# A hybrid attention layer on one core: fewer and larger DMAs, low parts on GpSimd, and SiLU on ScalarE

## The chip, the core and the metric

The kernel runs on one core of a Trainium2 chip. The metric is the device time of one execution, in microseconds (us). Before the change three executions took 2777.48 to 2780.52 us, with a median of 2779.14 us.

The core has a matrix engine (TensorE, PE in the profile; its weight loads are PEld), VectorE (DVE), ScalarE (ACT), GpSimd (POOL) and SyncE (SP), which here only issues DMAs. Each engine runs its own instructions in order; semaphores tie them together. An instruction that waits holds all that stand behind it on its engine, DMA issues included.

## The reference

One layer with D = 2048 over 2048 tokens in float32:

```python
h = rmsnorm(x, ln_gain)
q_a, k_a, v_a, g_a, b_c, c_c, x_c, g_c, q_m, g_m = split(h @ w_in)
o_a = swa_sink_attention(...)     # 16 heads of 64, 2 kv heads, chunks of 64 with 128 keys,
                                  # query/key norm, relative bias, a sink per head
o_c = b_c * causal_dwconv3(c_c * x_c)           # 512 channels
o_m = memory_cross_attention(...) # 4 heads of 128 over 256 memory tokens
mixed = concat([silu(g_a) * o_a, silu(g_c) * o_c, silu(g_m) * o_m])
out = x + mixed @ w_out
```

## The kernel before

Every float32 product is made of three multiplications of rounded parts: an operand is split into a high part (ScalarE copies it to fp32r) and a low part (the operand less its high part), and TensorE adds high*high, high*low and low*high. So each weight tile costs TensorE three passes, ScalarE one copy (line 765) and GpSimd one subtraction (`low`, line 655).

The work runs in slots. A slot is one piece of weights of 512 KB in a ring of four (`raw`), cut in two halves of 512 columns, and 24 multiplications of 128x512 (the KV slots have 48 of half that width). SyncE issues the load of slot n (`weights`, line 540) once the low parts of the slot four before it are made; ScalarE makes the high parts two slots ahead of TensorE, GpSimd the low parts behind it. So SyncE stands some five or six slots ahead of TensorE, and a position of its program is named by the slot whose weights it loads.

1. Sixteen slots project the 256 memory tokens; beside them the first 512 tokens are normalised and turned.
2. Four groups of 512 tokens, 52 slots each: KV in slots 0 to 3, query blocks QA0 (4 to 11), QA1 (12 to 19) and QM (20 to 27), then the conv's C, X and B (28 to 51). Written by hand into these slots is all other work of the group, in dictionaries at the head of the file that say at which slot an engine does what:
   - A query block is copied from the banks to `early` and squared (ScalarE), its means are summed (VectorE, `query_means`), the roots are taken (GpSimd, `rsqrt`, a power), the block is scaled (VectorE, `scale_queries`) and turned in 32x32 blocks into `ungated` (VectorE, `turn_queries`). SyncE then moves it to its place in `early` with four DMAs from SBUF to SBUF (`move_queries`, line 555), at its positions 20, 32 and 37. Scores begin at slot 17 for QA0, 33 for QA1, 34 for QM.
   - 24 attention units, one at each second slot from 17, from slot 33 at each: scores (TensorE), softmax (VectorE and ScalarE), a turn of the probabilities by VectorE and four DMAs by SyncE (`move_probs`, line 548), high part `pt_hi` (ScalarE, line 995), low part `pt_lo` (VectorE, line 1381), and three slots after the scores the values product (TensorE, line 1900).
   - The next group's x: four tiles of 128 tokens are loaded to `xt` by ScalarE's queue (`x_load`, line 776), squared, scaled, flipped (VectorE, line 1276), multiplied with the gain (VectorE, line 1286) and stored to `h_rows` in DRAM with four DMAs each (`h_store`, line 808). Later ScalarE issues four loads of 1 MB, in pieces of 512 bytes (`h_load`, line 814), and in slots 46 to 51 and 0 and 1 of the next group h is split: high part by ScalarE (line 891), low part by VectorE (`h_low`, line 1291), 16 of each. KV slot s of the next group needs parts 4s to 4s + 3.
   - Sums and differences of the gates' and the output's weights are made by GpSimd (`t_sum`) from `stage`, eight pieces a group, and stored to `w_sums`.
3. Eight pairs of 28 slots: gate columns and output columns with seven products in place of eight (a Strassen-like scheme, `PRODUCTS`). The pairs r = 0, 1, 4, 5 make gates, the others the output. VectorE makes the sums of the tokens' side (`a_sum`), their low parts (`a_low`, line 1592), the tiles of S2 (`s2_tiles`) and adds banks to results (`combine`). In a gated pair ScalarE takes tanh of half the gate (`gate_tanh`, line 1154), VectorE makes (tanh + 1) * gate (line 1632 for block c11, line 1648 for the others), and GpSimd multiplies this with the mixed rows (`mix`, line 724). The factor 0.5 of SiLU sits in the copies of the attention results and of the conv result. Products of a pair after two gated ones need these rows: A11 the first pair's, S2 and A12 the second's; the last block, c12, has tanh at slot 1 of the next pair, the gate at 5, the multiplication at 5 and 6.

## Time and profile before

| | |
|---|---|
| median of three executions | 2779.14 us |
| the profiled execution | 2779.99 us |
| its span in the profile | 2778.2 us |
| PE busy | 2631.3 us, 95% |
| DVE busy | 1855.8 us, 67% |
| ACT busy | 1258.1 us, 45% |
| POOL busy | 1741.5 us, 63% |
| DMA | 479.70 MB, mean 173 GB/s |

Busy time is the time in which an engine executes; register, semaphore and DMA-issuing instructions are not counted. A window's row gives the busy time of each engine in a stretch, the granted clock of TensorE as a share of full speed, the share of the DMA engines and GB/s. A bracket behind a row of the timeline is the idle time of that engine just before and what ended it.

### The profile page before, as it was taken

What the parts mean: (1) busy time and instruction counts of PE and PEld (TensorE: products, weight loads), DVE (VectorE), ACT (ScalarE), POOL (GpSimd) and SP (SyncE); (2) the same over time, 40 slices, a digit from 0 to 9 for tenths busy, and PEclk for the clock granted to TensorE, in tenths of its full rate; (3) what the DMA queues carried; (4) which work ended last, traced back from release to release, by engine and by line L of the source; (5) the groups of instructions that cost most, each with busy time, mean ns of one, the idle gap of its engine ahead of it and who ended that gap; (6) DMA issues with size and microseconds to landing.
All of it is one profiled execution on the core that took longest, in us unless ns stands there. A gap on an engine that the chain in (4) does not pass through costs nothing.

```text
span 2778.2 us, 33924 instructions
## 1 busy us (share of the span) xinstructions
PE 2631.3 (95%) x12092; PEld 2151.6 (77%) x12092; DVE 1855.8 (67%) x2324; ACT 1258.1 (45%) x2660; POOL 1741.5 (63%) x1190
## 2 busy tenths in 40 slices
PE   7999899998999989999899999999999999999999
PEld 6877678776777768777687778777888878877887
DVE  4347576376764666646666786887677786797667
ACT  6344353454443545434453445443444444443443
POOL 6577444775547755387554567766667567666766
PEclk9999999999999999999999999999999999999999
DMA  8566756666556666656668633247445633324444
GB/s 252 157 202 188 232 151 200 226 201 203 171 183 225 198 183 197 203 186 217 179 203 258 222 92 96 87 141 223 152 144 167 219 91 99 91 91 144 159 129 144
DMA packets 329613, 479.70 MB, mean 173 GB/s; under 512 B 19094, under 2 KB 135908, under 8 KB 326884
## 3 DMA queue, kind: packets, MB, share of 16 engines
q1 hardware_dynamic: 191412, 278.28, 33.7%
q10 hardware_dynamic: 138032, 199.25, 21.6%
q8 instruction: 97, 1.59, 0.2%
q14 instruction: 72, 0.59, 0.1%
HBM read 355.03 MB, written 84.67 MB: 158 GB/s over the span
## 4 chain that ended last, share of the span: by engine, by line
PE 52%; DVE 20%; issue 8%; ACT 7%; POOL 5%; DMA 4%; SPq 3%; ACTq 1%; DVEq 0%; POOLq 0%
PE acc L1729 6%; PE acc L1730 6%; PE acc L1731 6%; PE acc L1801 5%; PE acc L1803 5%; PE acc L1805 5%; POOL w_lo L655 3%; DMA probs_t<-blocks_t 3%; DVE a_lo L1592 3%; SPq L548 2%; DVE blocks_t L1458 2%; ACT probs L984 2%; PE ps_s L1801 2%; DVE s_sum L1587 2%; PE ps_o L1801 1%
## 5 line engine op out<-in xcount | busy, mean ns | idle before, releaser
L655 POOL TENSOR_TENSOR w_lo<-raw,w_hi 128x512 fp32r<-128x512 f32 x896 | 1307.8, 1475 | 949.1 <-ACT w_hi L765 947.2
L765 ACT ACTIVATE w_hi<-raw 128x512 fp32r<-128x512 f32 x896 | 544.5, 627 | 808.7 <-PE acc L1731 267.0
L1729 PE MATMUL acc<-w_hi,h_hi 128*128 128x512 f32 (+1 forms) x1024 | 377.9, 369 | 12.6 <-POOL w_lo L655 12.5
L1731 PE MATMUL acc<-w_hi,h_lo 128*128 128x512 f32 (+1 forms) x1024 | 372.9, 364 | 0.0
L1730 PE MATMUL acc<-w_lo,h_hi 128*128 128x512 f32 (+1 forms) x1024 | 372.7, 364 | 0.0
L1729 PE MATMUL acc<-h_hi,w_hi 128*128 128x512 f32 x768 | 319.6, 416 | 7.8 <-DVE early L1507 5.7
L1730 PE MATMUL acc<-h_lo,w_hi 128*128 128x512 f32 x768 | 306.1, 399 | 0.0
L1731 PE MATMUL acc<-h_hi,w_lo 128*128 128x512 f32 x768 | 305.6, 398 | 0.0
L1592 DVE TENSOR_TENSOR a_lo<-s_sum,a_hi 128x512 fp32r<-128x512 f32 x192 | 216.9, 1162 | 33.8 <-ACT a_hi L1080 29.5
L1729 PEld LDWEIGHTS acc<-w_hi,h_hi 128*128 128x128 f32 x1024 | 194.1, 190 | 52.8 <-POOL w_lo L655 21.2
L1731 PEld LDWEIGHTS acc<-w_hi,h_lo 128*128 128x128 f32 x1024 | 193.9, 189 | 30.8
L1730 PEld LDWEIGHTS acc<-w_lo,h_hi 128*128 128x128 f32 x1024 | 194.2, 190 | 28.8
L1080 ACT ACTIVATE a_hi<-s_sum 128x512 fp32r<-128x512 f32 x192 | 117.7, 629 | 172.1 <-DVE s_sum L1587 167.1
L1729 PEld LDWEIGHTS acc<-h_hi,w_hi 128*128 128x128 f32 x768 | 149.6, 195 | 45.6 <-POOL w_lo L655 9.0
L1801 PE MATMUL acc<-a_hi,w_hi 128*128 128x512 f32 x448 | 176.3, 394 | 7.8 <-issue 4.2
L1801 PE MATMUL acc<-w_hi,a_hi 128*128 128x512 f32 x448 | 175.0, 391 | 4.6 <-DVE a_lo L1592 4.4
L1803 PE MATMUL acc<-a_lo,w_hi 128*128 128x512 f32 x448 | 175.6, 392 | 0.0
L1805 PE MATMUL acc<-a_hi,w_lo 128*128 128x512 f32 x448 | 175.5, 392 | 0.0
L1803 PE MATMUL acc<-w_lo,a_hi 128*128 128x512 f32 x448 | 174.3, 389 | 0.0
L1805 PE MATMUL acc<-w_hi,a_lo 128*128 128x512 f32 x448 | 174.3, 389 | 0.0
L1731 PEld LDWEIGHTS acc<-h_hi,w_lo 128*128 128x128 f32 x768 | 148.2, 193 | 33.1
L1730 PEld LDWEIGHTS acc<-h_lo,w_hi 128*128 128x128 f32 x768 | 149.0, 194 | 30.6
(278 smaller groups left out, 5456.0 us busy)
## 6 DMA issues: line engine op xcount, KB each, us to landing
raw<-in_w_in SPq DMA_DIRECT2D x256, 512.0 KB, 4.3
raw<-w_sums SPq DMA_DIRECT2D x128, 512.0 KB, 3.7
w_sums<-stage ACTq DMA_DIRECT2D x32, 1024.0 KB, 5.4
probs_t<-blocks_t SPq DMA_DIRECT2D x384, 64.0 KB, 2.2
raw<-in_w_out SPq DMA_DIRECT2D x48, 512.0 KB, 3.6
early<-h_rows ACTq DMA_DIRECT2D x17, 1024.0 KB, 7.8
xt<-in_x ACTq DMA_DIRECT2D x16, 1024.0 KB, 8.6
stage<-in_w_in ACTq DMA_DIRECT2D x32, 512.0 KB, 4.7
```

The costliest lines, as they stand in the source:

```text
L548: sp.dma_start(probs_t[:, u % 2, i, :], blocks_t[32 * i:32 * i + 32, u % 2, :, :]).then_inc(moved[u % 2], 16)
L655: nc.gpsimd.tensor_tensor(w_lo[:, at, :], raw[:, slot_mod, HALF * half:HALF * half + HALF], w_hi[:, at, :].bitcast(F32), ALU.subtract).the ...
L765: nc.scalar.activation(w_hi[:, 2 * (slot_mod % 2) + half, :], raw[:, slot_mod, HALF * half:HALF * half + HALF], ACT.Copy).then_inc(hi_read ...
L984: e = nc.scalar.activation(s, s, ACT.Exp, bias=shift[:, p:p + 1], accum_out=total[:, p:p + 1])
L1080: nc.scalar.activation(in_32s(a_parts(j, h)[0]), a_source(j, h), ACT.Copy).then_inc(a_hi_ready, 1)
L1592: nc.vector.tensor_tensor(in_32s(lo), a_source(j, h), in_32s(hi.bitcast(F32)), ALU.subtract).then_inc(a_lo_ready, 1)
L1729: nc.tensor.matmul(dst, st[0], mv[0], start=first, stop=False)
L1730: nc.tensor.matmul(dst, st[0], mv[1], start=False, stop=False)
L1731: return nc.tensor.matmul(dst, st[1], mv[0], start=False, stop=last)
L1801: nc.tensor.matmul(banks[t][:, :], st[0], mv[0], start=first, stop=False, skip_group_check=True)
L1803: nc.tensor.matmul(banks[t][:, :], st[0], mv[1], start=False, stop=False, skip_group_check=True)
L1805: last = nc.tensor.matmul(banks[t][:, :], st[1], mv[0], start=False, stop=s == 3 and h == 1, skip_group_check=True)
```

## The change

- `h_rows` has another layout, and an x tile is stored with one DMA of 128 rows of 8 KB instead of four DMAs. The loads from it still have pieces of 512 bytes.
- A turned query block goes to a DRAM tensor `q_rows` with one DMA, at SyncE's positions 19, 32 and 37, and comes back with one, at 20, 33 and 38, after a wait for the store.
- One h load a group goes from ScalarE to SyncE, at the first KV positions of the next group; of the last group's eight loads five are issued by SyncE.
- `h_low` runs on GpSimd, in slots 47 to 51, 0 and 1, with other splits of the 16 parts.
- The first root of the first query block is taken ahead of the slot's weight low parts, the second behind; blocks are scaled and turned in the same two parts.
- The weight sums have other slots; conv blocks 1 and 2 are both at slot 48, block 3 at 49.
- ScalarE computes SiLU directly, from the bank or in place; VectorE's gate steps are gone, GpSimd multiplies at once. Block c12 has SiLU at slot 1 and the multiplication at slots 2 and 3 of the next pair; c22 is multiplied as three and one tile at 21 and 22. The factors 0.5 are gone.
- The first residual load of an output pair is at slot 2 instead of 6; product A12's first tiles wait for fewer mixed rows.

```diff
-RSQRT_AT = {12: ((0, 0), (0, 1)), 20: ((1, 0),), 21: ((1, 1),), 28: ((2, 0),)}
-SCALE_AT = {13: 0, 22: 1, 29: 2}
-Q_TURN_AT = {13: (0, 0, 4), 24: (1, 0, 1), 26: (1, 3, 4), 30: (2, 0, 2)}
+RSQRT_FIRST_AT = {12: (0, 0)}
+RSQRT_AT = {12: (0, 1), 20: (1, 0), 21: (1, 1), 28: (2, 0)}
+SCALE_AT = {12: ((0, 0),), 13: ((0, 1),), 22: ((1, 0), (1, 1)), 29: ((2, 0),)}
+Q_TURN_AT = {12: (0, 0, 2), 13: (0, 2, 4), 24: (1, 0, 1), 26: (1, 3, 4), 30: (2, 0, 2)}
-Q_MOVE_AT = {20: 0, 32: 1, 37: 2}
+Q_STORE_AT = {19: 0, 32: 1, 37: 2}
+Q_LOAD_AT = {20: 0, 33: 1, 38: 2}
-CONV_AT = {46: 0, 48: 1, 49: 2, 50: 3}
+CONV_AT = {46: (0,), 48: (1, 2), 49: (3,)}
-TANH_AT = {12: "c11", 21: "c22", 25: "c21"}
-GATE_AT = {21: "c22", 26: "c21"}
-MIX_AT = {13: ("c11", 0, 2), 14: ("c11", 2, 4), 21: ("c22", 0, 2), 22: ("c22", 2, 4),
+SILU_AT = {12: "c11", 21: "c22", 25: "c21"}
+MIX_AT = {13: ("c11", 0, 2), 14: ("c11", 2, 4), 21: ("c22", 0, 3), 22: ("c22", 3, 4),
-LAST_TANH_AT, LAST_GATE_AT, LAST_MIX_AT = 1, 5, {5: (0, 2), 6: (2, 4)}
+LAST_SILU_AT, LAST_MIX_AT = 1, {2: (0, 2), 3: (2, 4)}
-H_LOAD_AT = {35: (0, 1), 48: (2,), 49: (3,)}
-H_SPLIT_AT = {46: (0, 1), 47: (2, 3), 48: (4, 5), 49: (6, 7), 51: (8, 9)}
-H_SPLIT_NEXT = {0: (10, 11, 12, 13), 1: (14, 15)}
-TOP_LOAD_AT = {35: (0,), 48: (1,), 49: (3,), 50: (2,)}
-LOW_LOAD_AT = {46: 0, 48: 1, 50: 2, 52: 3}
+H_LOAD_AT = {35: 0, 38: 1, 49: 3}
+H_LOAD_POS = {1: 2}
+H_SPLIT_AT = {47: (0, 1), 48: (2, 3, 4), 49: (5, 6, 7), 50: (8, 9), 51: (10, 11)}
+H_SPLIT_NEXT = {0: (12, 13), 1: (14, 15)}
+TOP_LOAD_AT = {35: 0, 49: 3, 50: 2}
+LAST_LOAD_POS = {51: ("low", 0), 53: ("top", 1), 54: ("low", 1), 56: ("low", 2), 57: ("low", 3)}
-T_LOAD_AT = {7: 0, 12: 1, 17: 2, 22: 3, 28: 4, 33: 5, 38: 6, 43: 7}
-T_SUM_AT = {s + d: (n, 2 * (d - 1)) for s, n in T_LOAD_AT.items() for d in (1, 2)}
-T_STORE_AT = {s + 3: n for s, n in T_LOAD_AT.items()}
+T_LOAD_AT = {7: 0, 12: 1, 18: 2, 24: 3, 29: 4, 34: 5, 39: 6, 44: 7}
+T_SUM_AT = {8: (0, 0), 9: (0, 2), 14: (1, 0), 15: (1, 2), 19: (2, 0), 22: (2, 2), 25: (3, 0), 26: (3, 2),
+            30: (4, 0), 31: (4, 2), 35: (5, 0), 36: (5, 2), 40: (6, 0), 41: (6, 2), 45: (7, 0),
+            46: (7, 2)}
+T_STORE_AT = {10: 0, 16: 1, 23: 2, 27: 3, 32: 4, 37: 5, 42: 6, 47: 7}
...
+            def store_queries(g, kind):
                 sp.wait_ge(q_turned, g * 3 + kind + 1)
+                sp.wait_ge(q_in[kind], 16 * g)
+                sp.dma_start(q_rows[kind].rearrange("i (c j) x -> (i c) (j x)", j=4),
+                             flat(ungated, kind)).then_inc(q_out[kind], 16)
+            def load_queries(g, kind):
+                sp.wait_ge(q_out[kind], 16 * (g + 1))
+                sp.dma_start(flat(early, kind).rearrange("p (i x) -> p i x", i=4),
+                             q_rows[kind].rearrange("i p x -> p i x")).then_inc(q_in[kind], 16)
...
+            def h_low(g, k):
+                pool.wait_ge(x_hi, 8 + KT + g * KT + k + 1)
+                nc.gpsimd.tensor_tensor(in_32s(h_lo[:, k, :]), x_row(h_buffer(k // 4), k),
+                                        in_32s(h_hi[:, k, :].bitcast(F32)),
+                                        ALU.subtract).then_inc(x_free, 1)
...
                     if s in X_RSQRT_AT:
                         x_item(2 + TT + g * TT + X_RSQRT_AT[s])
+                    if s in RSQRT_FIRST_AT:
+                        query_root(g, *RSQRT_FIRST_AT[s])
                     low((s + 2) % 4, base + s + 2)
+                    if g:
+                        for k in H_SPLIT_NEXT.get(s, ()):
+                            h_low(g - 1, k)
+                    if g < GROUPS - 1:
+                        for k in H_SPLIT_AT.get(s, ()):
+                            h_low(g, k)
...
-                for i in range(4):
-                    act.dma_start(h_rows[(g + 1) % GROUPS, :, n, i, :, :].rearrange("p k a -> p (k a)"),
-                                  x_blocks[32 * i:32 * i + 32].rearrange("p (j x) -> p j x", j=4)
-                                  ).then_inc(h_stored, 16)
+                act.dma_start(h_rows[(g + 1) % GROUPS, 4 * n:4 * n + 4].rearrange(
+                    "i (c j) f -> (i c) (j f)", j=4), x_blocks).then_inc(h_stored, 16)
...
                     if block == "c11":
                         product_stands(act, r, 2, t)
-                        src = product_banks(r, 2)[t][:, :]
+                        nc.scalar.activation(stage[:, t, :], product_banks(r, 2)[t][:, :],
+                                             ACT.Silu).then_inc(silu_ready, 1)
                     else:
                         i = {"c22": 4, "c21": 5, "c12": 6}[block]
-                        act.wait_ge(sums_read, READS_A_PAIR * r + 4 * (i - 1) + t + 1)
-                        src = {"c22": u3, "c21": p1, "c12": u2}[block][:, t, :]
-                    nc.scalar.activation(stage[:, t, :], src, ACT.Tanh,
-                                         scale=0.5).then_inc(tanh_ready, 1)
+                        act.wait_ge(sums_read, reads_of(r) + reads_in(r, i) - 4 + t + 1)
+                        to = {"c22": u3, "c21": p1, "c12": u2}[block][:, t, :]
+                        nc.scalar.activation(to, to, ACT.Silu).then_inc(silu_ready, 1)
```

## Rows read from the trace of the kernel before

**Rows 1.** The page, part 1: busy us, share of the span, instructions.

```profile
PE 2631.3 (95%) x12092; PEld 2151.6 (77%) x12092; DVE 1855.8 (67%) x2324; ACT 1258.1 (45%) x2660; POOL 1741.5 (63%) x1190
```

**Rows 2.** Waits of all engines: us in total, times, longest.

```profile
PE ps_o L1900 <- DVE pt_lo L1381: 62.2, 23, 5.4
```

**Rows 3.** Windows: length, busy us of PE, PEld, DVE, ACT, POOL, clock, DMA.

```profile
522.00:537.00 15.00, 12.83 (x56) 9.97 (x55) 9.09 (x8) 2.30 (x4) 13.91 (x10) 1.00 0.85 236
228.00:250.00 22.00, 18.82 (x82) 13.89 (x81) 14.38 (x23) 12.03 (x27) 14.09 (x9) 0.92 0.70 225
587.00:609.00 22.00, 18.50 (x87) 13.95 (x87) 12.95 (x21) 12.25 (x26) 13.51 (x10) 1.00 0.76 247
630.00:650.00 20.00, 15.37 (x67) 12.02 (x66) 16.61 (x23) 4.33 (x16) 10.46 (x7) 0.91 0.57 158
292.00:312.00 20.00, 15.63 (x72) 12.13 (x69) 7.19 (x16) 7.25 (x23) 7.70 (x6) 0.91 0.73 205
650.00:670.00 20.00, 14.61 (x60) 11.42 (x59) 7.90 (x16) 7.75 (x24) 7.98 (x6) 0.83 0.73 199
400.00:440.00 40.00, 33.50 (x152) 27.64 (x152) 33.75 (x52) 16.27 (x41) 14.19 (x10) 0.87 0.57 160
758.00:798.00 40.00, 31.98 (x152) 26.27 (x151) 34.30 (x51) 17.10 (x42) 14.83 (x10) 0.91 0.56 163
1480.00:1530.00 50.00, 43.43 (x189) 35.37 (x188) 29.57 (x46) 16.45 (x33) 19.02 (x14) 0.93 0.95 284
1595.00:1655.00 60.00, 57.03 (x243) 46.17 (x242) 49.95 (x50) 25.89 (x46) 38.81 (x26) 0.97 0.33 96
1855.00:1883.00 28.00, 21.98 (x86) 17.36 (x85) 18.85 (x20) 8.02 (x15) 18.13 (x13) 0.88 0.63 190
2013.00:2167.00 154.00, 153.53 (x676) 126.29 (x675) 114.64 (x112) 67.34 (x116) 100.27 (x69) 1.00 0.49 157
```

**Rows 4.** Timeline, second group, slots 11 to 17: start, us, what.

```profile
507.74 0.82 DVE L1353 TENSOR_SCALAR q_mean<-q_sq 128x32 f32<-128x32 f32 x1
510.99 5.76 POOL L662 TENSOR_TENSOR q_scale<-q_mean,minus_half 128x16 f32<-128x16 f32 x2
537.98 0.37 PE L1872 MATMUL ps_s<-keys,early 64*128 64x128 f32 x1
```

**Rows 5.** Timeline of ScalarE, second group, slots 25 and 26.

```profile
589.75 3.32 ACTq L808 DMA_DIRECT2D h_rows<-early  x4
593.83 1.15 ACT L765 ACTIVATE w_hi<-raw 128x512 fp32r<-128x512 f32 x2 [6.85 <-issue]
```

**Rows 6.** Timeline of SyncE and TensorE, second group, slots 32 to 34.

```profile
644.09 8.61 SPq L555 DMA_DIRECT2D early<-ungated  x4
659.62 0.80 PE L1900 MATMUL ps_o<-pt_hi,vals 128*128 128x512 f32 x1 [5.39 <-DVE pt_lo L1381]
```

**Rows 7.** Timeline of GpSimd and VectorE, second group, slots 49 and 50.

```profile
776.95 6.33 POOL L655 TENSOR_TENSOR w_lo<-raw,w_hi 128x512 fp32r<-128x512 f32 x4 [4.73 <-ACT w_hi L765]
780.53 3.31 DVE L1291 TENSOR_TENSOR h_lo<-xt,h_hi 128x512 fp32r<-128x512 f32 x2
```

**Rows 8.** Source view of line 1291: durations in ns, min/median/max.

```profile
L1291 DVE TENSOR_TENSOR h_lo<-early,h_hi x36: 677/692/1777, 392.5 to 1158.0; 128x512 fp32r<-128x512 f32 x36
```

**Rows 9.** Timeline of ScalarE, last group, slot 50.

```profile
1498.49 4.53 ACTq L814 DMA_DIRECT2D x_low<-h_rows  x1
```

**Rows 10.** Timelines: VectorE in pair 0, slot 21; GpSimd in pair 2, slot 7.

```profile
1633.01 4.68 DVE L1648 SCALAR_TENSOR_TENSOR u<-stage,u 128x512 f32<-128x512 f32 x4
1869.97 2.48 POOL L724 TENSOR_TENSOR half_top<-u,half_top 128x512 f32<-128x512 f32 x2
```

**Rows 11.** The page, part 6: DMA issues, KB each, median us to landing.

```profile
w_sums<-stage ACTq DMA_DIRECT2D x32, 1024.0 KB, 5.4
xt<-in_x ACTq DMA_DIRECT2D x16, 1024.0 KB, 8.6
```

**Rows 12.** Groups of ScalarE's instructions by line: busy us, mean ns.

```profile
L1018 ACT ACT_TABLE_LOAD x1 | 1.3, 1283 | 3.3 <-issue 3.3
```

More of the change, by code:

```diff
@@ L330, in program @@
         q_turned = sem("q_turned")
+        q_out = [sem(f"q_out{kind}") for kind in range(3)]
         q_in = [sem(f"q_in{kind}") for kind in range(3)]
@@ L361, in program @@
         conv_step = sem("conv_step")
[L362 to L363 removed]
+        silu_ready = sem("silu_ready")
         mixed = sem("mixed")
@@ L454, in buffer_free, with reads_of, reads_in @@
                 eng.wait_ge(stored[block], 16 * nth_pair(r - 1) + 16)
+        def reads_of(r):
+            return sum(READS_A_PAIR - 4 * gating(n) for n in range(r))
+        def reads_in(r, i):
+            return 4 * (i - (gating(r) and i > 2))
         def gated_rows(r, block):
@@ L1640, in combine @@
                                             addend[:, t, :], ALU.add).then_inc(sums_read, 1)
-            def gate(r, block):
-                gates = {"c22": u3, "c21": p1, "c12": u2}[block]
-                done = 16 * nth_pair(r) + MIXED_COUNT[block]
-                for t in range(TT):
-                    dve.wait_ge(tanh_ready, done + t + 1)
-                    nc.vector.scalar_tensor_tensor(
-                        out=gates[:, t, :], in0=stage[:, t, :], scalar=1.0, in1=gates[:, t, :],
-                        op0=ALU.add, op1=ALU.mult).then_inc(gated, 1)
             for g in range(GROUPS):
@@ L1682, in _ @@
                         query_means(g, MEAN_AT[s])
-                    if s in SCALE_AT:
-                        scale_queries(g, SCALE_AT[s])
+                    for kind, part in SCALE_AT.get(s, ()):
+                        scale_queries(g, kind, part)
                     if s in Q_TURN_AT:
```

223 lines of the change are left out of this document (98 added, 125 removed).

## The prediction

> **What bounds the kernel now.** I read the page's busy times first. The reader is to see that TensorE's multiplications are busy for 2631.3 of 2778.2 us, so the other engines matter only where they make it wait, and 147 us of such waiting is all there is [rows 1]. The second loss is its clock: where the granted clock of a window is under 1.00, TensorE ran in part at 1.2 instead of 2.4 GHz, and each us at the lower level costs half a us of work. So I price a stretch as (length - PE busy) + (1 - clock) x length. Then the waits: the largest one by far ends on VectorE's pt_lo, the low part of the probabilities, 62.2 us in 23 waits [rows 2]. Then windows around each wait, each as it stands in one of the four token groups (or of the gated pairs) and repeated in the others, and the timeline inside them, for what the late engine did instead. A gated or ungated product pair without a wait is the measure: 676 multiplications in 154 us, so a slot of 24 takes 5.5 us [rows 3].
> - roots (slots 15, 16): 15 - 12.83 = 2.2 us, in 4 groups, 8.7 us [rows 3]. GpSimd computes both roots of the first query block in one piece, 5.76 us, and the weights' low parts run late behind it [rows 4].
> - third x tile (slot 26): 3.2 + 1.8 and 3.5 us, two groups of each kind, 17 us [rows 3]. ScalarE spends 3.32 us on issuing four DMAs, then one for x, and sits for 6.85 us before its next weight part [rows 5].
> - slot 32: 4.6 + 1.8 us [rows 3]. VectorE turns queries, flips and scales x there, and pt_lo comes after.
> - slot 34: 4.4 + 1.8 and 5.4 + 3.4 us, two of each, 30 us [rows 3]. SyncE issues the four moves of the last queries for 8.61 us, from 644.09 to 652.7, and the moves of the probabilities stand behind them; TensorE waits until 659.62, 5.39 us of it for pt_lo [rows 6].
> - change of group (slots 48 to 50): 6.5 + 5.2 and 8.0 + 3.6 us; three changes, the third a little cheaper, 33 us [rows 3]. VectorE makes h's low parts (780.53 to 783.8) just when pt_lo is due [rows 7].
> - start of the products: 6.6 + 3.5 us; ScalarE is held 4.53 us in one issue of h rows [rows 3, 9].
> - gated pairs, slot 23: 3.0 + 1.8 us, four pairs, 19 us [rows 3]. VectorE's four gate steps take 4.68 us, ahead of the sums that TensorE needs, and then alternate with GpSimd at 1.7 us each [rows 10].
> - the pair after two gated ones: 6.0 + 3.4 us, twice, 19 us [rows 3]; the last gating multiplications end at 1872.45, and the third product needs them [rows 10].
>
> **The change, part by part.**
>
> *Roots and query scaling.* The first root moves ahead of slot 14's low parts, the second stays behind. GpSimd's piece of 5.76 us becomes two of 2.9 with 2.5 us of low parts between them. Slot 14's low parts end where the first root would have started to hurt; I leave 0.7 us of the 8.7: -8. If the mean came late the root would hold the low parts; it ends at 508.6 (507.74 + 0.82), before GpSimd is through with what stands ahead [rows 4]. The turns come earlier too: first root done at about 511.5, low parts 2.6, second root 2.9, half a scaling 1.7, two turns 2.1: 520.8 in place of 524.3.
>
> *One DMA for each x tile.* Four issues of 3.32 us become one of about 0.6, so ScalarE is free 2.7 us earlier. But the next step on ScalarE there is the square of x's third tile, and its load takes 8.6 us in the median [rows 11]; the weight-sum load of this stretch moves from slot 22 to 24 and now stands ahead of it in the same queue. The bytes are the same. Bounds: +4 us (the load becomes the wait, 1 us a group) to -16 (nothing is left); nearest is the row of the load, so -4. The weight sums' other new slots I put at nothing: 1.3 us steps beside GpSimd's waits.
>
> *Slot 32.* Nothing of VectorE's work there is changed: 0, bounds -3 and +3.
>
> *Queries through DRAM.* One store and one load replace four moves. SyncE loses 8.61 us of issuing and issues the probabilities right behind the store; but it then waits for the store to land before the load, and all weight loads stand behind that wait, for 5.4 to 8.6 us (a store of the same size in the median, and the slower x load [rows 11]). The weights bear this: SyncE already waits at these places. The round trip is the question: store and load at 5.4 to 8.6 each, 10.8 to 17.2 us. The first block has from 520.8 to the first scores at 537.98, less the 2.2 us won, 15.0 us [rows 4]: about enough. The last block has from 644.1 to some 657 (the values ahead of its scores ran at 659.62, and their own wait shrinks [rows 6]): 13 us, where four moves now take as long. So slot 34 gets its probabilities in time and then waits for queries, 2 to 4 us with some slow clock: of 30 us I take 10. Bounds: -28 and +8.
>
> *Low parts of h on GpSimd.* VectorE loses 16 steps a change (0.69 us in the median alone, up to 1.78 beside GpSimd [rows 8]), and pt_lo no longer stands behind them: -31 of 33. The conv blocks move one slot forward, two at slot 48, which the last group shows without a wait at these places. What is late next is GpSimd: from slot 47 to slot 3 of the next group it has 14 + 16 steps. At 1.58 us each (four took 6.33 beside VectorE [rows 7]) that is 47 us; seven slots of 5.5 us and the attention's multiplications between them give some 42 to 48. So the last ones, which open KV slot 3, come 0 to 5 us late: +8 over three changes (2.7 each, idle and clock). Bounds of the whole part: -31 and -5. I take -23.
> Rows show an exclusive use of something by the pair: the same h_lo step takes 0.68 alone and up to 1.78 us, and GpSimd's step lengthens as well [rows 7, 8, 10]. The Trainium skill (SBUF — State Buffer, "Who interferes with whom") says why: a VectorE step with two inputs in SBUF and a GpSimd step that reads SBUF lock each other out for whole instructions. By this rule the move doesn't take the load off VectorE's path entirely, because each h_lo on GpSimd can hold pt_lo, and by the row it holds it 1.3 us at most; the sum stays, and the rule is the ground for the second rival below.
>
> *h loads on SyncE.* ScalarE keeps two loads at the end in place of five, so the 4.53 us issue goes and the last copy of slot 51 comes earlier: -6 of 10.1. Bounds 0 and -10. The weight loads now stand behind 1 MB each; they are issued about three slots (16 us) before use.
>
> *SiLU.* Per gated pair VectorE loses 16 steps, GpSimd keeps its 16, ScalarE keeps 16. The gate steps ahead of slot 23's sums (4.68 us) are gone, three multiplications of GpSimd instead of two stand beside them: -18 of 19, bounds -12 and -19. The last block is multiplied at slots 2 and 3, not 5 and 6, some 16 us earlier against a wait of 5.6: the wait goes. But these four steps now fall beside VectorE's dense steps for S2, at 1.7 us each; I leave 2.4 us a pair: -14 of 19, bounds -6 and -19. Tables: the trace has one load of 1283 ns and so holds tanh and exp together [rows 12]. SiLU adds one such load, or one for each return; between the products only copies stand beside it, so once, and it lies before slot 12's copies: 0. The Trainium skill (ScalarE: Activation LUTs, "Table sets: the hidden batching unit") says that copy is in every set, and its "What ACT_TABLE_LOAD costs" gives about 2.66 us for a switch; by that the sum would not change either.
>
> **Sum.** -8 - 4 + 0 - 10 - 23 - 6 - 18 - 14 = -83 us. The profiled execution took 2779.99 us (span 2778.2 and 1.8 around it), so 2697; its distance to the median of 2779.14 is 0.85, so 2696.
>
> **Rivals.**
> 1. *The round trip is late (slower).* Store and load each take what the slowest transfer takes beside the others (x loads have a median of 8.6 us and start beside 1 MB of h rows). From 15 us on the first block's scores wait, from 13 us on the last block's. At 21 us the waits are 6 and 8 us, with 3.4 us of clock each: (9.4 + 11.4) x 4 = 83 us, and slot 34's 10 are not won: 2696 + 93 = 2789. It decides over the sign when the trip passes some 20 us. For it: issues at 644 already take 8.61 / 4 = 2.2 us each, so the queues are full there. Against it: 4 transfers of 256 KB with small pieces are now one with 8 KB pieces.
> 2. *GpSimd becomes the bound at the change of group.* All 30 steps at 1.74 us are 52 us, 7 us late, with 3.4 us of clock 10.4 us, three times; VectorE's pt_lo loses 1.3 us twice a change as well: 31 + 8 - 8 = +31: 2727. For it the sum above, which leaves no reserve; against it that VectorE has 16 steps fewer there, so more of GpSimd's run at their undisturbed pace.
> 3. *The transfers are no limit.* One large DMA takes the 5.4 us of the weight sums' store: the third x tile gives 14, slot 34 gives 26, the change of group 29: 2696 - 10 - 16 - 6 = 2664.
> 4. *Nothing moves:* another wait takes each place (the slot 32 wait grows by what the others lose, since pt_lo follows its own chain). Then only the products' 32 us are won: 2747. Against it: the waits in different slots have different engines behind them.
>
> **How the numbers follow.** Forecast 0.48 (own range 2675 to 2715), rival 3 0.22, rival 2 0.14, rival 4 0.07, rival 1 0.09. The range leaves out rival 1, rival 4 and the far edge of rival 3: 2650 to 2740. A change under 0.2%, 5.6 us, can't be told from none here; 0.03 for that, where rival 1 is half as strong. Slower 0.07, faster 0.90.
>
> **What would show it.** Right: no PE wait on pt_lo at slots 26, 48 and 50, one at slot 32 of the old 4.6 us, none on a_lo at slot 23, SyncE with one short issue per query block, VectorE's busy time lower by about 110 us and GpSimd's higher by about 65. Wrong: PE waits on the queries' load at the first scores (rival 1), on h_lo of GpSimd in KV slots 2 and 3 (rival 2), on the bank that ScalarE empties at slot 28 (the x tile), or more than one or two table loads. The forecast falls if the pairs still take the old time at slot 23, or if the groups win less than 25 us together.

## The result and the profile after

The changed kernel takes 2760.94 us (median of five runs, 2754.41 to 2765.77) against 2779.14 us (2777.28 to 2780.52): a ratio of 0.9933, interval [0.9914, 0.9952]. It is 18 us faster where 83 were forecast, outside the forecast range of 2650 to 2740 on the slow side. The profiled execution took 2756.15 us, 23.8 us less than that of before.

The page of the changed kernel, part 1 (busy us, share of the span, instructions), answers to [rows 1]:

```profile
PE 2626.1 (95%) x12092; PEld 2148.6 (78%) x12092; DVE 1811.2 (66%) x2220; ACT 1260.2 (46%) x2661; POOL 1815.4 (66%) x1238
```

TensorE was idle for 147 us before and for 128 us now. VectorE lost 45 us, not the 110 forecast, with 104 instructions fewer. The steps that left it (h's low parts and the gates) had taken 50.1 + 56.2 + 9.9 = 116 us in the kernel before, so what stayed takes some 70 us longer. GpSimd gained 74 us, near the 65 forecast. TensorE's waits that answer to [rows 2]:

```profile
PE ps_o L1903 <- DVE pt_lo L1411: 62.8, 18, 5.6
PE ps_t L1869 <- DMA early<-q_rows: 13.5, 4, 4.4
```

The wait on pt_lo is the same to 0.6 us, in 18 places instead of 23, and the first read of the queries that came through DRAM is new. So the change took away the steps that it was meant to take away, and pt_lo was late behind others. The windows of the changed kernel, columns as in [rows 3]; in order: slots 15 and 16, slot 26, slot 32, slot 34, the change of group, the end of the last group, slot 23 of pair 0, the start of pair 2:

```profile
519.00:530.00 11.00, 11.00 (x50) 9.13 (x49) 6.01 (x5) 2.31 (x4) 10.92 (x8) 1.00 0.88 298
587.00:600.00 13.00, 9.73 (x37) 7.57 (x36) 7.70 (x15) 6.48 (x17) 8.08 (x7) 0.87 0.74 286
630.00:645.00 15.00, 9.49 (x30) 7.30 (x29) 14.75 (x19) 4.20 (x15) 11.90 (x8) 0.77 0.48 167
651.00:664.50 13.50, 11.05 (x42) 8.70 (x41) 8.23 (x17) 6.88 (x21) 2.93 (x2) 0.87 0.72 233
754.00:784.00 30.00, 23.92 (x98) 18.99 (x97) 25.25 (x32) 13.64 (x35) 24.50 (x17) 0.89 0.74 216
1477.00:1504.00 27.00, 22.26 (x92) 17.76 (x91) 17.38 (x31) 8.78 (x19) 9.83 (x8) 0.87 0.96 255
1635.00:1641.00 6.00, 6.00 (x28) 4.99 (x27) 6.00 (x4) 2.35 (x4) 6.00 (x4) 1.00 0.30 86
1839.00:1865.00 26.00, 23.59 (x97) 19.01 (x97) 20.80 (x20) 12.41 (x22) 16.22 (x11) 0.93 0.57 170
```

TensorE has no idle time at all in slots 15 and 16 and in slot 23. The other six still lose. For its length the third window is the worst of them, with 5.5 us of idle time and 15 x 0.23 = 3.5 us of clock in 15 us.

TensorE signals the end of each half of a slot, so the two traces can be laid side by side. The length of a slot is here the time from the signal of its first half to that of the next slot's first half; the attention's products written at the slot, and TensorE's waits for them, lie in it. The differences (waits and clock together), over all groups or pairs, in us, changed minus before:

| place | forecast | measured |
|---|---|---|
| slots 14 to 16 (roots) | -8 | +2.2 - 4.2 - 6.9 = -8.9 |
| slots 21, 22, 24 | none | +8.4 |
| slot 26 (third x tile) | -4 | +4.7 |
| slot 30 | none | +2.5 |
| slot 32 | 0 | +3.9 |
| slot 34 (queries) | -10 | -3.3 |
| slots 48 to 51, three changes of group | -23 | -4.8 - 8.1 + 5.0 + 1.7 = -6.2 |
| slots 49 to 51 of the last group, and pair 0's first six (h loads) | -6 | +0.3 + 0.7 = +1.0 |
| slots 16, 23, 25 of the gated pairs | -18 | -1.8 - 15.8 + 2.3 = -15.3 |
| pairs 2 and 6, slots 4 and 7 | -14 | +7.9 - 16.7 = -8.8 |
| the rest | none | -1.8 |

The rows add up to -23.8 against -83, a gap of 59 us. The largest part of it is the change of group, 17 us; the places for which nothing was forecast (slots 21 to 24, 30 and 32) are 15. A single row of 2 to 5 us for slots 26 to 34 is no more than two executions of the same code can differ by, as the experiments show; the runs below that undo a part say more than the row.

### The profile page after: what moved, and what is told of

The parts are those of the page before. It is cut to its first block, busy times and chain, and to the rows that moved or that the text cites. A ratio compares the mean times of both kernels' runs of the same rounds, so it can differ in the third digit from the quotient of the medians.

```text
span 2754.4 us, 33797 instructions
## 1 busy us (share of the span) xinstructions
PE 2626.1 (95%) x12092; PEld 2148.6 (78%) x12092; DVE 1811.2 (66%) x2220; ACT 1260.2 (46%) x2661; POOL 1815.4 (66%) x1238
## 4 chain that ended last, share of the span: by engine, by line
PE 49%; DVE 21%; issue 8%; DMA 8%; ACT 7%; POOL 4%; SPq 2%; ACTq 1%; DVEq 0%
PE acc L1801 5%; PE acc L1803 5%; PE acc L1805 5%; PE acc L1729 5%; PE acc L1730 5%; PE acc L1731 5%; DMA probs_t<-blocks_t 4%; DVE a_lo L1619 3%; POOL w_lo L720 2%; DVE s_sum L1614 2%; DVE blocks_t L1487 2%; SPq L595 2%; ACT probs L1025 2%; DVE probs L1478 2%; DMA xt<-in_x 1%
## 5 line engine op out<-in xcount | busy, mean ns | idle before, releaser
L1619 DVE TENSOR_TENSOR a_lo<-s_sum,a_hi 128x512 fp32r<-128x512 f32 x192 | 226.1, 1212 | 37.7 <-ACT a_hi L1123 34.3
L1729 PEld LDWEIGHTS acc<-w_hi,h_hi 128*128 128x128 f32 x1024 | 194.8, 190 | 46.0 <-POOL w_lo L720 14.5
```

Source lines behind the costliest of these rows:

```text
L1619: nc.vector.tensor_tensor(in_32s(lo), a_source(j, h), in_32s(hi.bitcast(F32)), ALU.subtract).then_inc(a_lo_ready, 1)
L1729: nc.tensor.matmul(dst, st[0], mv[0], start=first, stop=False)
```

## What stands ahead of the late steps

Four places of the changed kernel, each in a timeline (start, us, engine line, operation, tiles, [idle before <- what ended it]).

Slot 26, ScalarE:

```profile
583.15 1.12 ACTq L955 DMA_DIRECT2D stage<-in_w_in  x2
585.12 0.35 ACTq L887 DMA_DIRECT2D h_rows<-early  x1
585.50 0.69 ACTq L856 DMA_DIRECT2D xt<-in_x  x1
586.29 1.15 ACT L845 ACTIVATE w_hi<-raw 128x512 fp32r<-128x512 f32 x2 [3.95 <-issue]
591.39 0.63 ACT L1036 ACTIVATE pt_hi<-probs_t 128x512 fp32r<-128x512 f32 x1 [3.94 <-DMA probs_t<-blocks_t]
```

The four issues of 3.32 us [rows 5] are one of 0.35, and w_hi starts 0.5 us before TensorE's signal in the middle of slot 26 instead of 3 us behind it. But the probabilities, issued by SyncE from 582.93 on, are now what pt_hi waits for. The load for the weight sums (two issues of 512 KB, line 955), which the change put at slot 24, starts beside them, and the slowest of the four moves lands 6.5 us after its issue (median of the whole kernel: 2.4 us).

Slot 32, VectorE, the steps ahead of pt_lo:

```profile
633.45 3.42 DVE L1319 TENSOR_TENSOR early<-early,gain_of 128x2048 f32<-128x2048 f32 x1
636.79 1.74 DVE L1411 TENSOR_TENSOR pt_lo<-probs_t,pt_hi 128x512 fp32r<-128x512 f32 x1
```

In the kernel before the same two steps took 2.29 and 0.68 us, and GpSimd was idle from 637.5 to 644.4. Now its weight sums, one slot later than they were, run beside them:

```profile
634.68 3.31 POOL L751 TENSOR_TENSOR stage<-stage 128x512 f32<-128x512 f32 x1
638.07 1.61 POOL L753 TENSOR_TENSOR stage<-stage 128x512 f32<-128x512 f32 x1
```

Slot 34, SyncE:

```profile
642.37 0.34 SPq L602 DMA_DIRECT2D q_rows<-ungated  x1
644.53 4.92 SPq L595 DMA_DIRECT2D probs_t<-blocks_t  x4
649.48 0.59 SPq L587 DMA_DIRECT2D raw<-in_w_in  x1
650.12 0.49 SPq L608 DMA_DIRECT2D early<-q_rows  x1
```

The 8.61 us of issues of [rows 6] are gone; the moves of the probabilities, 3.79 us before, take 4.92 us to issue. From the store's issue to TensorE's first read of the queries at 656.76 are 14.4 us, within the 10.8 to 17.2 of the prediction.

Slot 50, VectorE, and beside it GpSimd:

```profile
768.69 0.70 DVE L1503 SCALAR_TENSOR_TENSOR ungated<-early,vecs,ungated 128x511 f32<-128x511 f32 x1
769.43 1.67 DVE L1506 SCALAR_TENSOR_TENSOR ungated<-early,vecs,ungated 128x510 f32<-128x510 f32 x1
771.13 1.64 DVE L1503 SCALAR_TENSOR_TENSOR ungated<-early,vecs,ungated 128x511 f32<-128x511 f32 x1
772.80 1.63 DVE L1506 SCALAR_TENSOR_TENSOR ungated<-early,vecs,ungated 128x510 f32<-128x510 f32 x1
774.47 1.63 DVE L1411 TENSOR_TENSOR pt_lo<-probs_t,pt_hi 128x512 fp32r<-128x512 f32 x1
```

```profile
768.72 3.50 POOL L720 TENSOR_TENSOR w_lo<-raw,w_hi 128x512 fp32r<-128x512 f32 x2
772.19 5.04 POOL L737 TENSOR_TENSOR h_lo<-xt,h_hi 128x512 fp32r<-128x512 f32 x3
```

h's low parts are gone from VectorE [rows 7]. But conv block 2, now at slot 48 beside block 1, has taken their place ahead of pt_lo. In the kernel before it stood behind pt_lo and its two steps took half the time:

```profile
783.76 0.68 DVE L1381 TENSOR_TENSOR pt_lo<-probs_t,pt_hi 128x512 fp32r<-128x512 f32 x1
784.36 0.74 DVE L1474 SCALAR_TENSOR_TENSOR ungated<-early,vecs,ungated 128x511 f32<-128x511 f32 x1
785.13 0.75 DVE L1477 SCALAR_TENSOR_TENSOR ungated<-early,vecs,ungated 128x510 f32<-128x510 f32 x1
```

TensorE waits 5.21 us for this pt_lo, where it had waited 4.2.

## The experiments

A median is of 4 executions (10 for the roots in halves and for the four stores), beside executions of the kernel before on the same chip, whose medians were 2777 to 2781 us; a ratio is to that kernel. Where slots are compared, it is in the one profiled execution of each kernel, and a place differs there even between kernels that do the same in it, slots 26 to 34 and 50 most: the run with the gates alone has 3.5 us more in slot 26 than the kernel before, and the run with the later multiplication 5.5 us more in slot 34 than the changed kernel, over four groups each. Slots 14 to 16, and slots 7 and 23 of the pairs, repeat within 0.2 us.

**The conv blocks apart**, alone:

```
-CONV_AT = {46: (0,), 48: (1, 2), 49: (3,)}
+CONV_AT = {46: (0,), 48: (1,), 49: (2,), 50: (3,)}
```

> The changed kernel with the conv blocks back where they were: block 1 at slot 48, block 2 at 49, block 3 at 50, instead of 1 and 2 at 48 and 3 at 49; all else as changed. Theory A (VectorE's order): in slot 50 TensorE waits 5.2 us because four conv steps of 1.65 us, each alternating with a GpSimd h_lo, stand ahead of pt_lo. With two of them behind it, pt_lo comes 3.3 us earlier: the wait of slot 50 falls from 5.2 to about 1.9 us in groups 0, 1 and 2, with less slow clock, 3 to 5 us a change and 9 to 15 us in all: about 2744 beside the changed kernel's 2756 profile. Theory B (transfers): pt_lo is late because the probabilities' transfers run beside the h loads: the wait stays at 5 us and the time at 2756. Theory C: the conv steps come back as a wait one slot later (the two steps ahead of the next attention sum): slot 50 wins 3 us, slot 51 loses as much.

2764.71 us, ratio 0.9943 [0.9928, 0.9958]: no gain. Slot 50 fell by 16 us in the four groups, its wait in the second group from 5.21 to 1.91 us, just as theory A says; slot 51 grew by 24. Theory C, and more than that. Of VectorE in slot 51 of this kernel, the longer steps:

```profile
783.05 1.14 DVE L1518 TENSOR_TENSOR edge<-vecs,carry 128x4 f32<-128x4 f32 x1
784.18 1.23 DVE L1520 TENSOR_TENSOR edge<-vecs,carry 128x4 f32<-128x4 f32 x1
785.45 1.19 DVE L1522 TENSOR_TENSOR ungated<-ungated,edge 128x4 f32<-128x4 f32 x1
789.12 2.48 DVE L1543 TENSOR_TENSOR ungated<-acc,ungated 128x512 f32<-128x512 f32 x4
```

Steps on four elements a partition take 0.15 to 0.17 us each where GpSimd is idle. Beside its low parts (of the weights and of h, back to back from 775.7 to 791.5) four of the six take 1.1 to 1.2 us, and so does the copy of 128x8 behind them. The emptying of the banks (line 1543), for which TensorE waits 4.95 us, stands behind these seven.

**h's low parts back on VectorE**, with the conv blocks and splits in their old slots:

```
-                nc.gpsimd.tensor_tensor(in_32s(h_lo[:, k, :]), ...
+                nc.vector.tensor_tensor(in_32s(h_lo[:, k, :]), ...
```

> The changed kernel with h's low parts back on VectorE, in their old slots, and the conv blocks in theirs; the h row loads stay on SyncE as changed. Theory A (the move to GpSimd gave a little: slot 48 and 49 lost their waits, slot 50 kept its own): slots 48 and 49 get back 1.4 and 2.5 us of waiting in three changes of group, slot 50 stays near 4: 4 to 7 us slower than the changed kernel. Theory B (the move gave what the sum said, and something else took it, such as the h loads on SyncE): this run is 20 us slower or more, near 2780. Theory C (the move gave nothing): within 2 us of the changed kernel.

2760.94 us, ratio 0.9932 [0.9917, 0.9947], the changed kernel's own median. Theory C: the part for which I had put 23 us (low parts, splits and conv slots together) was worth nothing in this kernel. Slots 48 and 49 got 12.4 us back, as theory A said; slot 50 lost 7.6, and small things the rest.

**The weight sums in their old slots**, all else as changed:

```
-T_LOAD_AT = {7: 0, 12: 1, 18: 2, 24: 3, 29: 4, 34: 5, 39: 6, 44: 7}
+T_LOAD_AT = {7: 0, 12: 1, 17: 2, 22: 3, 28: 4, 33: 5, 38: 6, 43: 7}
 (steps one and two slots behind the load, the store three)
```

> The changed kernel with the weight sums (their loads, GpSimd's four steps a unit, their stores) back in the slots of before. Theory A: their new slots are what took back the gains of the token groups: the load of 1 MB issued at slot 24 runs beside the moves of the probabilities (6.5 us instead of 2.2 us from issue to landing) and holds slot 26; the steps at slots 31 and 32 run beside x_gain and pt_lo and make them 3.42 and 1.74 us instead of 2.29 and 0.68, which holds slot 32; those at 22 and 25 hold slots 21 to 24. Put back, slot 26 falls from 3.6 us of waiting to under 2, slot 32 from 5.5 to 4.6, slots 21 to 24 by 2 us a group: 12 to 19 us less in all, near 2740. Theory B (slot 26 waits for something that the one x DMA brought, the h store of 1 MB and the x load in one burst): slot 26 keeps its 3 to 4 us, and the gain is under 8 us. Theory C: the split roots need the new slots, and slots 14 to 16 get their old 8 us back: no change in all.

2735.71 us, ratio 0.9839 [0.9824, 0.9854]: 25 us less than the changed kernel: theory A, and more than it said. ScalarE in slot 26:

```profile
583.38 0.68 ACTq L856 DMA_DIRECT2D xt<-in_x  x1
584.16 1.16 ACT L845 ACTIVATE w_hi<-raw 128x512 fp32r<-128x512 f32 x2 [3.94 <-PE acc L1731]
585.22 0.62 ACT L1036 ACTIVATE pt_hi<-probs_t 128x512 fp32r<-128x512 f32 x1
```

pt_hi has no wait in front of it (the four moves of its probabilities land within 2.4 us), and TensorE's wait for pt_lo in slot 26 falls from 3.27 to 0.16 us; 1.6 us for GpSimd's low parts are left. Slot 26 is 9.1 us shorter in the four groups, slots 21, 22 and 24 another 9.2, slot 32 2.1, and slots 49 and 50 of the last group 7.1. Slots 15 and 16 got 9.3 us longer: what I had booked to the roots. The edit moves loads, GpSimd's steps and stores together; no run moves the load of slot 24 alone.

**The first two units new, the others old** (a unit is here one of a group's eight pieces of weight sums; unit 0 has the same slots in both kernels, so against the run above this moves unit 1 alone):

```
+T_SUM_AT = {8: (0, 0), 9: (0, 2), 14: (1, 0), 15: (1, 2)}   # units 2 to 7: old slots
```

> The changed kernel with the weight sums of units 0 and 1 in their new slots and those of units 2 to 7 (loads, steps, stores) in the slots of before. Theory A: the two sets of slots have opposite signs: unit 1's new steps (slots 14 and 15 instead of 13 and 14) are what empties slots 15 and 16 (2.3 + 7.0 us in four groups came back when all were undone), and the later units' new slots are what costs at slots 21 to 32. This mixture has both gains: 7 to 9 us below the kernel with all sums in the old slots (2735.7), near 2728. Theory B: the two sets hang together (unit 2's early load at slot 17 or its steps at 18 and 19 undo slot 16's gain): 2735 or more.

2731.93 us, ratio 0.9839 [0.9824, 0.9853]. Slots 15 and 16 lost exactly those 9.3 us again, and slots 19, 20 and 22 grew by 7.0; the sum is between the theories, and the ratio does not tell it from the run with all sums old.

**The roots in halves, on the kernel before:**

> The kernel before with only the query roots and the scaling in halves: the first root ahead of slot 14's low parts, the second behind; the weight sums in their old slots. Theory A: slots 15 and 16 lose 2.2 us of waiting a group and slot 14 gets 0.5: -7 to -9 us, near 2771. Theory B (the weight sums' steps of the same slots must move too, or the second root stands behind them): under 4 us.

2775.16 us, ratio 0.9989 [0.9978, 1.0000]. Slot 14 +2.2, slot 15 -1.9, slot 16 unchanged at 7.2 us. Its wait, 1.43 us before, in this kernel:

```profile
531.16 0.50 PE L1745 MATMUL acc<-w_hi,h_hi 128*128 128x512 f32 x1 [1.46 <-POOL w_lo L656]
```

Theory B: the splitting of the root alone moves part of the wait by a slot. With the roots split, it is the sums' steps of unit 1, one slot later, that emptied slots 15 and 16. Whether they would do it with the root in one piece, no run shows.

**The gates alone, on the kernel before** (SiLU, no gate steps on VectorE, the last block at slots 2 and 3):

> The kernel before with only the gates changed: SiLU on ScalarE, no VectorE gate steps, the last block multiplied at slots 2 and 3; the token groups as before. Theory A (this part is independent of the rest): slot 23 of four pairs loses its 3.9 us each, slots 16 and 17 0.5, slot 7 of pairs 2 and 6 loses 8.3 and slot 4 gains 4.0 each: -16 - 2 + 2 - 17 + 8 = -25 us, near 2755. Theory B (the wait in slot 4 comes from the loads of h rows on SyncE, or from the weight loads behind them): without them slot 4 has no wait, and the pairs after two gated ones win all of their 8.3: near 2747. Theory C: half of the gain of the products comes from the earlier start that the groups give: over 2765.

2757.34 us, ratio 0.9925 [0.9904, 0.9945]: 20 us, 25 expected, and as much as the whole change wins. Slot 23 lost 15.8, slot 7 16.7, slot 4 gained 6.3, as in the changed kernel. So theory A for the size, and not B; what the change does to the token groups came to nothing in sum.

**The last gated block one slot later** (slots 3 and 4):

> The changed kernel with the last gated block multiplied at slots 3 and 4 instead of 2 and 3. Theory A (slot 4 waits for S2's first tile because VectorE's S2 steps alternate with GpSimd's four gate multiplications at 1.75 us each): in pairs 2 and 6 the steps ahead of the first S2 low part run with fewer of them beside, slot 4's 2.4 us of waiting and its slow clock go or halve, and nothing else waits, since the third product needs these rows only at slot 8: 4 to 8 us faster. Theory B (slot 4 waits for S2 whatever GpSimd does, as pair 0 shows, which has 2.4 us there without a gated block before it): the time stays within 2 us. Theory C: the wait of slot 7 comes back: slower.

2758.95 us, ratio 0.9928 [0.9911, 0.9946]. The time is that of theory B, its reason is not: slot 4 of pairs 2 and 6 did lose its 3.9 us each, as theory A says, and slot 5 took 2.7 and 4.0. The wait goes where the multiplications go.

**Four stores of h instead of one**, into the new layout:

```
-                act.dma_start(h_rows[(g + 1) % GROUPS, 4 * n:4 * n + 4]..., x_blocks)
+                for i in range(4):
+                    act.dma_start(h_rows[(g + 1) % GROUPS, 4 * n + i]..., x_blocks[32 * i:32 * i + 32])
```

> The changed kernel with each h store as four DMAs again, into the new layout. Theory A: with the weight sums' load now the limit at slot 26, four issues instead of one cost ScalarE 2.7 us more there and in slot 33, and slot 26 or 34 is 1 to 2 us longer a group: 4 to 10 us slower. Theory B: the issues had been the limit nowhere (the x load's landing or the probabilities' is): within 2 us. Theory C (large single DMAs are what crowds the queues): 3 us faster or more.

2779.09 us, ratio 1.0006 [0.9994, 1.0017]: 18 us slower, far more than theory A. Slot 26 took 4.0 of them, the size of my term, and slot 34 7.1. The largest part, 12.9, is in slot 18, a place without a wait in either kernel. ScalarE there, and TensorE's wait:

```profile
537.32 0.37 ACTq L964 DMA_DIRECT2D w_sums<-stage  x1
537.73 5.07 ACTq L888 DMA_DIRECT2D h_rows<-early  x4
542.84 1.71 ACTq L856 DMA_DIRECT2D xt<-in_x  x1
544.65 1.16 ACT L845 ACTIVATE w_hi<-raw 128x512 fp32r<-128x512 f32 x2 [9.94 <-issue]
```

```profile
547.92 0.65 PE L1731 MATMUL acc<-w_hi,h_hi 128*128 128x512 f32 x1 [2.12 <-POOL w_lo L720]
```

Unit 1's store, four h stores and an x load meet at slot 16 of the new order. The kernel before has four h stores there as well, but unit 1's store a slot earlier, and its slot 18 is as short as the changed kernel's (5.4 us). So the 12.9 us point to the two together, the new order and the four stores; no run has four stores in the changed kernel with the old order.

**The queries by four moves again**, otherwise as changed:

> The changed kernel with the queries moved as before, four transfers inside SBUF on SyncE, with no trip through DRAM. Theory A: the trip takes 14.3 us for the last block (store 7.5, load 6.6) and gives slot 34 a wait on the queries of 2.4 to 4.4 us where the probabilities' low part had been late by 4 to 5: back to the moves, slot 34 has its old 4.3 to 5.4 us of waiting on pt_lo: 3 to 8 us slower than changed. Theory B: the moves are as good as the trip once GpSimd and ScalarE issue less: within 2 us. Theory C (the trip is dearer than the moves): faster by over 3 us.

2756.72 us, ratio 0.9909 [0.9892, 0.9925] against 2760.94 and [0.9914, 0.9952]: 4 us faster by the medians, between theories B and C. The intervals overlap, and the profiled execution is 5.8 us slower than the changed kernel's; so theory A falls and the other two can't be told apart. Slot 34 lost 10.2 us, and slots 35, 38 and 40 took 10.3. SyncE in this kernel:

```profile
642.76 6.62 SPq L602 DMA_DIRECT2D early<-ungated  x4
```

The same four moves that were issued in 8.61 us before [rows 6] take 6.62 us here, with one h store issued just ahead (at 641.41) instead of four around them. The duration is not the moves' own.

**The h loads on ScalarE again**, beside the old slots of the sums:

> The changed kernel with all weight sums in the old slots, and in addition the h row loads on ScalarE in their old slots (five at the end of the last group, four a change of group), instead of half of them on SyncE. Theory A: the issue of 4.5 us on ScalarE comes back and holds slot 51 of the last group, 6 us longer, while the start of the products (slot 4 of pair 0, 3.6 us of waiting) is relieved as its weights no longer stand behind the loads: 2 to 8 us slower than the kernel with the sums alone undone (2735.7). Theory B: where the loads are issued is nothing; the wait only changes its slot: within 2 us.

2743.49 us, ratio 0.9876 [0.9859, 0.9893], against 2735.71 and [0.9824, 0.9854]: 8 us slower, theory A. Slot 51 of the last group took 6.1, and slot 4 of pair 0 gave 4.7. The move to SyncE is worth about my 6 us or a little more, but only with the sums in their old slots: in the changed kernel slot 50 of the last group is 6.0 us longer than before, and the old slots of the sums give 5.5 of it back.

**h's low parts shared out** (GpSimd k 0 to 3 at slots 46 and 47 and 4 to 7 at 50 and 51, VectorE the rest behind them), on the mixed sums:

> As the mixture of sums, and h's low parts shared out: k 0 to 3 on GpSimd at slots 46 and 47, 4 to 7 on GpSimd at 50 and 51, 8 to 15 on VectorE at slot 51 and in the next group; the conv blocks as changed. Theory A (at the change of group neither engine is short of time; VectorE's steps and pt_lo are long because GpSimd's run beside them, 1.65 us instead of 0.7): with no h_lo on either engine at slots 48 and 49, pt_lo comes in time: slot 50's wait falls from 5.2 to under 1.5 us, three times, with its slow clock: 12 to 24 us below the mixture. Theory B (the late loads of h rows and their low parts are the next limit): waits of the first KV slots on h_lo take half of it or more.

2730.44 us, ratio 0.9833 [0.9817, 0.9850]. Both theories fall: slot 50's wait stood at 5.25 us. The four conv steps still took 1.48 to 1.66 us each, now beside the weights' low parts. So it is not h_lo that holds pt_lo there, but four conv steps ahead of it, each long beside whatever GpSimd step runs; the run after next takes two of them away.

**x's last gain one slot later**, on that kernel, and alone on the changed one:

```
-X_GAIN_AT = {6: 0, 15: 1, 23: 2, 30: 3}
+X_GAIN_AT = {6: 0, 15: 1, 23: 2, 31: 3}
-H_STORE_AT = {7: 0, 16: 1, 24: 2, 32: 3}
+H_STORE_AT = {7: 0, 16: 1, 24: 2, 33: 3}
```

> As the kernel with the shared low parts, and the gain of x's last tile one slot later on VectorE (31 instead of 30, its store at 33): behind pt_lo instead of ahead of it. Slot 32's wait of 4.6 us was untouched by the change. Theory A: x_gain (2.29 us, 3.42 beside GpSimd) is what stands ahead of pt_lo there: the wait falls to about 2.3 us or less in each of four groups, 9 to 16 us in all with the clock. Theory B: the store that follows then collides with the queries' round trip, and slot 34 gives it back: within 4 us.

> The changed kernel with one number changed: the gain of x's last tile at VectorE's slot 31 and its store at 33. Theory A (slot 32 is a limit of its own, of four times 5.5 us and their clock, which the change lengthened by 0.9 us a group): the wait falls by 3 us a group: 15 to 24 us faster than the changed kernel, near 2740. Theory B: with the weight sums' steps still at 31 and 32, the wait goes from x_gain to them: under 8 us.

2708.23 us, ratio 0.9757 [0.9742, 0.9771], and 2738.45 us, 0.9855 [0.9841, 0.9870]: 22 us either way: theory A in the second, and more than it said in the first. Slot 32 fell by 17.8 and by 26.3 us in four groups. Its VectorE in the second:

```profile
626.82 2.04 DVE L1309 STREAM_TRANSPOSE early<-xt 128x512 f32<-128x512 f32 x2
628.76 0.70 DVE L1411 TENSOR_TENSOR pt_lo<-probs_t,pt_hi 128x512 fp32r<-128x512 f32 x1
```

**The conv blocks apart, on the shared low parts and the later gain:**

> As the kernel with the gain one slot later and the shared low parts, and the conv blocks one a slot (48, 49, 50) instead of two at 48. Theory A: slot 50's 5.25 us come from four conv steps at 1.65 us ahead of pt_lo, whichever GpSimd step runs beside; slot 51's loss in the earlier run of this edit came from the edge steps beside GpSimd's h low parts (1.2 us each instead of 0.16), of which there are now two instead of four there: slot 50 falls to about 1.9 us in three groups and slot 51 gets back less than half: 8 to 15 us below the 2708.2 of the kernel without it, near 2697. Theory B: as before, slot 51 takes all of it: within 3 us of 2708, or slower.

2700.69 us, ratio 0.9716 [0.9697, 0.9735]: 8 us less than 2708.23, the lower edge of theory A. Slot 50 lost 12.2 us, and slot 51 took 0.8: GpSimd is idle from 753.0 to 756.5 of the second group, and the six edge steps in that stretch take 0.16 us each. Each of the two edits had been worth nothing alone, conv apart on the changed kernel and the shared low parts on the mixed sums.

**And on that kernel, with the queries moved inside SBUF:**

> As that kernel, with the queries moved inside SBUF by four transfers as in the kernel before. Theory A: the trip through DRAM is worth nothing here: slot 34's wait on the queries (3.2, 4.7 us) becomes one of 2 us on pt_lo, and slots 35 to 40 take 2 to 3 us a group, as in the changed kernel: within 4 us of the run beside it. Theory B: with the weight sums back in their slots the four moves find free queues: 8 us faster or more. Theory C: the trip was what kept SyncE free: slower by over 4 us.

2691.59 us, ratio 0.9682 [0.9666, 0.9698], the fastest version: 3.2% under the kernel before and 69 us under the changed one. By the medians 9 us less than the run above, theory B. But the intervals just touch, and the profiled executions, the slowest of this kernel and the fastest of the other, have 2695.02 against 2693.71. Slot 34 lost 18.3 us, slots 35, 38 and 41 took 11.6 and slot 32 5.8. SyncE:

```profile
622.39 4.53 SPq L603 DMA_DIRECT2D early<-ungated  x4
626.97 3.09 SPq L596 DMA_DIRECT2D probs_t<-blocks_t  x4
```

4.53 us in place of 8.61, with no h store issued in this stretch (the next is at 636.27; the 1 MB store of the sums at 620.40 is as near as it was). So four h stores, one and none go with 8.61, 6.62 and 4.53 us for the same four moves, and the trip through DRAM is then no gain, and perhaps a loss of 9 us. The page of this kernel, part 1:

```profile
PE 2603.7 (97%) x12092; PEld 2130.2 (79%) x12092; DVE 1819.2 (68%) x2244; ACT 1258.6 (47%) x2661; POOL 1779.3 (66%) x1214
```

## Why the prediction was wrong, step by step

Two steps failed: the weight sums' new slots, put at nothing, cost 25 us, and the change of group, put at -23, gave 6 and nothing when undone. The largest row of the gap is the second; the first is spread over many rows.

- **Weight sums' new slots: a term put at nothing.** I put them "at nothing: 1.3 us steps beside GpSimd's waits". Undone, the kernel is 25 us faster. I priced the steps by their time on GpSimd alone, and left out what they do to VectorE's steps beside them (slot 32: 2.29 and 0.68 us became 3.42 and 1.74) and that the 1 MB load runs beside the probabilities' moves (slot 26).
- **Low parts of h: -23, measured -6.2, and nothing when undone.** Slots 48 and 49 won 12.9 us; slots 50 and 51 took 6.7 back. The failed step is "the conv blocks move one slot forward, two at slot 48, which the last group shows without a wait". The last group of the kernel before shows no such thing: it has neither the next group's low parts nor two blocks at slot 48. With two there its slot 50 took 14.5 us (12.4 in the run with the later multiplication), against 8.5, 10.0 and 11.7 us in the three kernels with the old conv slots and VectorE's h_lo, and 11.0 with the blocks apart. I named the mutual slowing and then put it at "1.3 us at most" for pt_lo. It applies to four of the five steps from the first conv step to pt_lo, 1 us each. That is the rule of the Trainium skill (SBUF — State Buffer, "Who interferes with whom") for a VectorE step with two SBUF inputs beside a GpSimd step that reads SBUF; the timeline of slot 50 agrees, 1.63 to 1.67 us against 0.70. Rival 2, GpSimd late for the first KV slots, did not occur: no engine waited for an h_lo.
- **Roots: right number, wrong cause; luck.** -8.9 against -8, but the halves alone made these three slots 0.3 us longer, and with the roots split unit 1's sums gave 9.3. The row that I read (5.76 us of root, then a late low part) was true. The next steps in GpSimd's order, the sums, still stood ahead of the low part for which TensorE waits in slot 16.
- **Third x tile: -4, measured +4.7.** The issues went as forecast. I looked for the next limit in x's own load; it was the probabilities' moves. With the sums undone that wait is gone and the slot 9.1 us shorter, 4.4 less than in the kernel before: about the gain that I had forecast, which the sums took. The size lies a little past the far bound that I gave (+4), by another mechanism.
- **Slot 32: 0, measured +3.9.** "Nothing of VectorE's work there is changed" holds for the list of steps and not for their duration. The cheapest gain of the kernel lay here, 22 us for one step and its store one slot later, and I passed over it because the change did.
- **Queries: -10, measured -3.3**, and no gain that the intervals show against the moves. Mechanism as forecast: 14.4 us of round trip, 2.5 to 4.4 us of wait at slot 34. What I had wrong is that I took the 8.61 us of issues for a property of the moves. Rival 1 (the trip over 20 us) did not occur.
- **h loads on SyncE: -6, measured +1.0**, and 8 us without the sums' new slots. The mechanism was right; the sums held the same place.
- **SiLU: -18, measured -15.3; the earlier mix: -14, measured -8.8.** Both mechanisms right. In the first, slot 25 took 2.3 us. In the second I allowed 2.4 us a pair for the beat with S2; it is 3.9, with the clock. The trace has two table loads of 1.28 us, the second at 1573.56 in pair 0, with no wait of TensorE behind it, as forecast.
- **Rival 4 ("nothing moves except the products", 2747)** was nearest, and I gave it 0.07. The argument against it was that the waits have different engines behind them. In slots 26, 32 and 50, which took back or kept their time, TensorE's wait ends on pt_lo each time, and pt_lo stands in VectorE's one queue, behind steps that a busier GpSimd makes longer.
- The sum added each gain as if the other parts were absent. Two pairs of edits show how wrong that can be, in both directions: conv apart and shared low parts (0 and 0 alone, 8 us less together), and the new order of the sums with four h stores (18 us more than with one).

What is not settled: why slots 21 to 24 share the 8 us of the sums as they do; how the 9 us of slot 26 divide between the sums' load and their steps; and how much of slot 34's remaining wait belongs to the h store. With that store a slot later, slot 34 lost 5.1 us in one kernel and took 3.9 in the other, both within its scatter.

## What to carry to other kernels

A moved step costs what it does to its neighbours: list the steps of the partner engine and the transfers that will lie beside it in the new slot, and price those at their slow duration, before booking its own time at nothing. Price a gain at a wait only after listing all that stands ahead of the late step in its engine's queue; the first thing removed is seldom all. And read the large waits that the change does not touch: one slot's order was worth as much here as the whole change.

## What the runs showed of the hardware

- VectorE's slowing beside GpSimd is by the instruction, not by the byte. Beside back-to-back GpSimd steps of 1.24 us a VectorE step on 128x4 elements goes from 0.16 to 1.1 to 1.25 us, about the length of one GpSimd step, while a 64x256 step with one input in PSUM stays at 0.42 us. The Trainium skill (same section) calls the port pair that the two engines share an exclusive lock; these rows agree, and they show that small steps pay most for their size.
- The time that a DMA issue holds its engine depends on what else is issued. The same four query moves took 8.61 us [rows 6], 6.62 and 4.53 us; each of the 64 h stores of the kernel before took 0.56 to 3.25 us; a low-rows load took 4.53 us on ScalarE [rows 9] and 0.53 in the median of the eight.
- Less waiting did not give clock back at first. The idle time fell by 19 us in the changed kernel, and the time at the lower of TensorE's two levels (1.2 GHz) hardly did: 109 us before, 106 after. Waits of over 4 us became 10 from 12, but waits of over 5 us 7 from 5, and each of these is followed by 3.4 or 6.8 us at that level. In the fastest version, with no wait over 2.4 us on pt_lo, it is 34 us.
